# Low parts written over the raw blocks, and nine buffers for gathered rows

**Profiler page.** One profiled execution on the slowest core, in us unless ns is written; L12 is line 12 of the kernel. 1 busy time (PEld: TensorE's weight loads), 2 busy tenths in 40 slices (PEclk: granted clock), 3 DMA queues, 4 the chain that ended last, 5 costly groups with the idle time before them and its releaser, 6 DMA issues.

```text
span 2407.9 us, 36631 instructions
## 1 busy us (share of the span) xinstructions
PE 2247.6 (93%) x13843; PEld 1994.1 (83%) x13843; DVE 1813.1 (75%) x2242; ACT 940.3 (39%) x1031; POOL 1103.3 (46%) x618
## 2 busy tenths in 40 slices
PE   6989999899999998989898898989999999999998
PEld 5878778788899998989898898988877777877777
DVE  3555465544348899999877778875988989898888
ACT  4364454542243443343333333334333333333332
POOL 1020110111001877878887788774554545444441
PEclk9999999999999999999999999999999999999999
DMA  5453454549333569999999999999999999999996
GB/s 192 139 196 108 139 167 131 184 166 394 128 123 125 142 201 319 361 354 379 367 385 349 354 368 384 386 338 328 403 412 413 413 413 412 411 412 412 413 412 272
DMA packets 221521, 722.70 MB, mean 300 GB/s; under 512 B 55673, under 2 KB 105625, under 8 KB 154872
## 3 DMA queue, kind: packets, MB, share of 16 engines
q1 hardware_dynamic: 113872, 380.68, 42.2%
q0 software_dynamic: 87408, 318.89, 36.4%
q10 hardware_dynamic: 20151, 22.05, 2.7%
HBM read 679.70 MB, written 41.83 MB: 300 GB/s over the span
## 4 chain that ended last, share of the span: by engine, by line
PE 28%; DMA 24%; POOL 21%; DVE 16%; issue 9%; DVEq 1%; ACT 1%; SPq 1%; ACTq 0%; POOLq 0%
POOL g_dense L492 15%; DMA v_raw<-in_v_tab 9%; PE banks L1350 8%; PE banks L1352 8%; PE banks L1351 8%; DMA a_tile<-a_dense 8%; DVE h L1294 5%; POOL u_row L486 5%; DMA g_dense<-route,route_place 3%; DMA u_row<-in_u_tab,route_place 3%; DVE v_lo L1300 2%; DVE ring_lo L1300 1%; DVEq L849 1%; DVE u_lo L1212 1%; DMA a_dense<-gelu_out 1%
## 5 line engine op out<-in xcount | busy, mean ns | idle before, releaser
L492 POOL DMA_INDIRECT g_dense<-route,route_place x256 | 517.0, 2019 | 311.4 <-DVE route_place L1205 176.5
L1352 PE MATMUL banks<-xT_hi,u_lo 128*128 128x256 f32 x2048 | 591.3, 289 | 0.0
L529 POOL DMA_INDIRECT v_row<-in_v_tab,route_place x128 | 340.5, 2660 | 385.1 <-DVE h L1294 366.3
L1352 PEld LDWEIGHTS banks<-xT_hi,u_lo 128*128 128x128 f32 x2048 | 405.6, 198 | 0.0
L1254 DVE CUSTOM_DVE_ANT_0 u_row<-u_row,banks 128x2048 f32<-128x2048 f32 x128 | 292.0, 2284 | 105.5 <-DMA u_row<-in_u_tab,route_place 102.8
L871 DVE TENSOR_TENSOR ring_lo<-raw,ring_hi 128x2048 fp32r<-128x2048 f32 x72 | 164.9, 2291 | 218.0 <-ACT ring_hi L556 217.6
L1294 DVE SCALAR_TENSOR_TENSOR h<-v_row,w_values,h 128x2048 f32<-128x2048 f32 x128 | 300.2, 2345 | 0.7
L1350 PE MATMUL banks<-xT_hi,ring_hi 128*128 128x256 f32 (+1 forms) x768 | 234.6, 305 | 21.5 <-DVE u_lo L1212 21.5
L1351 PE MATMUL banks<-xT_lo,ring_hi 128*128 128x256 f32 (+1 forms) x768 | 233.3, 304 | 0.0
L790 ACT ACTIVATE gelu_out<-gelu_out 128x256 f32<-128x256 f32 x128 | 53.4, 417 | 433.9 <-DVE gelu_out L1246 433.8
L1350 PE MATMUL banks<-v_hi,w_hi 128*128 128x512 f32 x512 | 202.0, 395 | 18.9 <-DVE v_lo L1300 18.8
(11 more groups left out here) (265 smaller groups left out, 5443.1 us busy)
## 6 DMA issues: line engine op xcount, KB each, us to landing
v_raw<-in_v_tab SPq DMA_DIRECT2D x128, 1024.0 KB, 14.8
u_raw<-in_u_turned SPq DMA_DIRECT2D x64, 1024.0 KB
raw<-in_u_turned SPq DMA_DIRECT2D x64, 1024.0 KB, 6.9
raw<-in_w_in SPq DMA_DIRECT2D x160, 256.0 KB, 3.5
raw<-in_w_out SPq DMA_DIRECT2D x64, 256.0 KB, 4.3
g_dense<-zeros POOLq DMA_DIRECT2D x16, 1024.0 KB, 29.0
raw<-in_w_pq SPq DMA_DIRECT2D x64, 256.0 KB, 3.7
a_dense<-gelu_out ACTq DMA_DIRECT2D x128, 128.0 KB
```

The source lines that it names most:

```text
L492: pool.indirect_dma_start(out=places, out_offset=bass.IndirectOffsetOnAxis(ap=routeU[:, t, 2, j:j + 1], axis=0), in_=route[:, t, 0, j:j + ...
L529: pool.indirect_dma_start(out=vrow[k % NVB][:, :], out_offset=None, in_=rows, in_offset=bass.IndirectOffsetOnAxis(ap=routeU[:, NT - 1, 1, ...
L1352: return MM(out, l1, h2, start=False, stop=last)
```

**Timings so far.**

| what | value |
|---|---|
| median of three runs | 2410.3 us (2409.66 to 2417.13) |
| the profiled execution | 2409.49 us |
| its span in the profile | 2407.9 us |
| PE busy | 2247.6 us (93%) |
| DVE busy | 1813.1 us (75%) |
| ACT busy | 940.3 us (39%) |
| POOL busy | 1103.3 us (46%) |
| HBM traffic over the span | 300 GB/s |

**Task.**

```python
def peer_block(xb, w_pq, sub_keys, u_tab, v_tab):
    ...
    g = jax.nn.softmax(best, axis=-1)
    u = jnp.take(u_tab, eidx, axis=0)
    a = jax.nn.gelu(jnp.einsum('thkd,td->thk', u, xb).astype(jnp.float32))
    vv = jnp.take(v_tab, eidx, axis=0)
    return jnp.einsum('thk,thkd->td', (g * a).astype(xb.dtype), vv)
```

**Modification.** The low part of a block is written into the buffer that held the raw block, in all four slots, and the separate buffers for low parts go. The next raw block of a slot is therefore loaded when TensorE has finished the step that read the slot, and no longer when the low part has been computed. The four freed places become four more buffers for gathered rows, nine in all.

```diff
--- before.py
+++ after.py
@@ -91,7 +91,7 @@
 TD = SEQ
 N_SCATTER = TD // P * PH * TOPK
 SLOTS = PH * TOPK
-NVB = 5
+NVB = 9
 VS = 4
 LAG = 4
 
@@ -258,8 +258,8 @@
         vraw = [at("v_raw0", WK + 32, [P, D])[:, :], at("v_raw1", WK + 40, [P, D])[:, :],
                 at("v_raw2", MX + 24, [P, D])[:, :], at("v_raw3", MX + 32, [P, D])[:, :]]
         vH = [ringH[:, 0, :], ringH[:, 1, :], at("v_hi2", 0, [P, D], F32R)[:, :], at("v_hi3", 8, [P, D], F32R)[:, :]]
-        vL = [ringL[:, 0, :], ringL[:, 1, :], at("v_lo2", 16, [P, D], F32R)[:, :], at("v_lo3", 24, [P, D], F32R)[:, :]]
-        vrow = [at(f"v_row{i}", kb, [P, D]) for i, kb in enumerate((WK + 24, 32, 40, 80, 88))]
+        vL = [at(f"v_lo{i}", kb, [P, D], F32R)[:, :] for i, kb in enumerate((WK + 32, WK + 40, MX + 24, MX + 32))]
+        vrow = [at(f"v_row{i}", kb, [P, D]) for i, kb in enumerate((WK + 24, 32, 40, 80, 88, 64, 72, 16, 24))]
         wval = at("w_values", WK + 48.5, [P, SLOTS])
 
         psum = ctx.enter_context(nc.psum_tensor("banks", [P, 8, 512], F32))
@@ -406,7 +406,7 @@
                     v_routes(it * 2 + par, par)
                     for q in range(2):
                         s = 2 * par + q
-                        sp.wait_ge(lo_done, it * VS + (s + BASE_V - 1))
+                        sp.wait_ge(split_used, it * VS + (s + BASE_V - 1))
                         v_weights(it * VS + s, s)
             sp.wait_ge(row_used, SLOTS)
             sp.dma_start(y_rows[NT - 1], hh[:, NT - 1, :]).then_inc(y_out, 16)
```

**After the run.** Change in run time: +0.98%.

The kernel takes 2438.32 us with the change (median of 4 runs, 2433.22 to 2442.84) against 2409.98 us before (4 runs, 2406.98 to 2417.13): a ratio of 1.0098, 95% interval 1.0068 to 1.0129, slower. The profiled execution took 2439.2 us, its span is 2437.6 us.

A forecast was written before the change was run, and what follows sets the result against it. DMA bandwidth was taken to bound the second table's stage, TensorE and VectorE following closely. Most of the later reload's delay would be absorbed; 0.14 us a step over 124 steps adds 18 us, giving 2428 us, between 2403 and 2475.

The forecast's parts named there:

- bandwidth sets the pace: Second table's stage, about 1,665 to 2,400 us: DMA engines carry 413 GB/s with no idle share; TensorE and VectorE follow closely.
- more buffers for rows buy nothing: Second table's stage: additions wait only 0.5 us for rows in 550 us, so more buffers buy nothing by themselves.
- The way to a faster kernel: Second table's stage: needed transfers land sooner, nine buffers keep DMA busy, a third of TensorE's 37 us waiting goes; 2398 us; chance faster 0.15.
- landing times fall and take up most of the delay: Second table's stage: fewer blocks in flight share the bandwidth, so landing falls from 15.1 us; about 11 us are enough.
- the routes count as well as the blocks: Second table's stage: routes, landing in 16.2 us, have to fall likewise; the product waiting for them holds up VectorE.
- The remainder of 0.14 us a step: Second table's stage: the part of the later reload's delay not absorbed, 0.14 us a step over 124 steps, 18 us.
- a loop (landing, copy, addition, subtraction, step): Loop over four slots, second table's stage: 15.1, 1.92, 2.35, 2.28 and 5.6, in all 27.2 us against 23.2 available.

**Why the prediction was right, and the size of one term.**

The prediction was 2428 us, slower with a chance of 0.60; the kernel went from 2409.98 to 2438.32 us, 28.3 us longer (interval of the ratio 1.0068 to 1.0129, that is 16 to 31 us).

**The main cause.** SyncE waits for the end of TensorE's step ahead of each reload of a raw block, where it waited for the low part before, and the routes (the tokens' weights, which VectorE multiplies) stand behind that wait in the same queue. With this one wait moved and nothing else of the change, the kernel took 2438.26 us, a ratio of 1.0081 (1.0051 to 1.0111). When VectorE waits for the routes and TensorE stalls, neither blocks nor routes are issued until the step has ended, and the DMA engines, which set the pace, run dry: 400 GB/s in place of 412 from 1750 to 2300 us, which is 16 us of 550. One such place with the change: TensorE stood idle for 2.3 us behind late routes, SyncE then issued nothing for 9.3 us (1951.6 to 1960.9), and the rate fell to 345 GB/s in the next 10 us. It takes both parts to be late. With the routes issued one block earlier and the blocks late the ratio was 1.0007 (0.9983 to 1.0030) at 411 GB/s; with the routes late and the blocks early it was 1.0022 (0.9998 to 1.0046) at 412 GB/s.

**That bandwidth sets the pace**: held. In the kernel before every 10 us from 1750 to 2300 us ran at 409 to 419 GB/s with a DMA share of 1.00 to 1.04, while TensorE was idle for 30 of the 550 us and VectorE for 61. Of eight kernels, the four that ran at 411 or 412 GB/s over these 550 us (that before, and those with routes or blocks issued early) lie within 0.4% of the kernel before; the four at 399 to 405 are 0.7 to 1.0% longer. The Trainium skill, page "DMA: Bandwidth & Descriptors", section "Specifications", states a fabric ceiling of 435 GB/s; the 412 GB/s of these traces lie under it.

**That more buffers for rows buy nothing**: held. With five buffers in place of nine the changed kernel took 2432.99 us, a ratio of 1.0070 (1.0044 to 1.0095) against 1.0098 (1.0068 to 1.0129). The additions waited 0.5 us for rows before and 0.4 us after. The way to a faster kernel that the prediction named, nine buffers that keep the engines busy, did not come about: the rate is 400 GB/s with nine and 402 with five.

**That landing times fall and take up most of the delay**: held. Blocks landed after 9.2 us in place of 15.1 (1900 to 1960 us), where the prediction asked for about 11, and routes after 10.2 in place of 16.2. That the routes count as well as the blocks held more strongly than it was put: they are one of the two parts without which there is no loss.

**The remainder of 0.14 us a step, 18 us in all**: about right in size, but put without a row that gives it, so that the nearness is in part luck. From the fifth low part, the first of a reloaded block, to the last, a step took 5.80 us before and 5.93 with the change: 0.13 us a step, 16 us over 123 steps. With five buffers and the later wait the whole kernel became 0.70 or 0.81% longer, 17 or 20 us. The prediction took the remainder as what stays of a loop (landing, copy, addition, subtraction, step) that is too long on average, and did not say how it was shared between blocks and routes. With the landing of 9.2 us that loop is some 21 us and fits into four steps; more than half of what the rate lost came in single places where a stall of TensorE held back the whole of SyncE's queue, six stretches of 10 us under 380 GB/s against none before. Late blocks alone cost nothing measurable.

**The other 10 us.** Two pieces that are not in the sum make the whole longer than 18 us; they are seen in the two profiled executions, whose spans differ by 29.7 us. That with the change reached the end of the first table's stage some 6 us later than that before (the last low part of the first slot starts at 1635.9 and 1629.9 us). The same point lies at 1635.5 us in the kernel with the blocks late and the routes early, whose time does not differ from before, so it isn't counted to the change. From there to the end of the span it is 778.0 us before and 801.7 us after, 23.7 us longer: 16 from the fifth to the last low part of the second table, and 9 from the first to the fifth (41.5 us in place of 32.9), less 1 in the rest. In that stretch the four extra gathers are issued (1668.5 to 1674.7 us) around the first routes that are reloaded, and VectorE waits 14.1 us for these routes in place of 8.8.

**What is left open.** Whether the extra gathers cost these 9 us is argued and not shown. For it speaks that the same wait is 14.0 us with nine buffers and early routes, and 6.4 to 9.2 us in three kernels with five buffers and the later wait on blocks. The times point the same way, 0.28% (1.0098 against 1.0070) and 0.31% (1.0038, 1.0020 to 1.0057, against 1.0007, 0.9983 to 1.0030), some 7 us each, but in both pairs the intervals overlap. With the four gathers held back until the fourth low part, the wait was 8.6 us again but a later one of 10.9 us came in its place, and the time stayed (2437.55 us). Against it speaks that the same stretch took 40.8 us with five buffers and late routes, in the profile of the longest of ten executions of that kernel.

**What to carry to other kernels.**

In a stage that transfers bound, be wary of a wait of the issuing queue that hangs on the engine which the transfers feed: where the small transfers that this engine needs next stand behind the wait too, a short stall is followed by a dry queue. The wait alone did no harm here (1.0007 with the routes issued ahead of it). Before a reload is tied to a later event, look at what else stands behind the same wait in program order; here a reordering of the issue, routes one block ahead, gave back the rate (411 in place of 399 GB/s) at no cost in room. Falling landing times and unchanged lists of waits can go with a slower kernel: read the rate over the stretch, and the stretches of 10 us in which it dips. And a run whose time stays the same does not show that a cost is absent: look in its trace whether the wait that was to go has only moved.

**What the runs showed of the hardware.**

In one place of the kernel with the change TensorE stood idle for 2.3 us for a low part, and in the 10 us around it its granted clock was 0.83: matmuls of 128x512 took 0.43 us each, the lower of its two levels (1.2 and 2.4 GHz), then 0.23 again. The Trainium skill, page "TensorE: Matmul & The Clock Gate", section "Part 1: The HAM clock gate", says that the gate passes half of the pulses when the array was not busy and all of them once it is; the trace agrees, with 0.43 against 0.23 us. Such falls occur in the kernel before as well (one from 1700 to 2380 us) and in the kernels with only the blocks or only the routes late, where the rate from 1750 to 2300 us held at 411 or 412 GB/s; with the routes late the granted clock over these 550 us was 0.98, as with the change, and a step took 5.89 us against 5.88 before. By themselves they cost little in this stage, which transfers bound.

Fewer blocks in flight were enough for the full rate than the kernel before keeps: 2.5 blocks at 412 GB/s before, and with blocks late and routes early 93 x 9.9 / 550 = 1.7 at 411 GB/s; with both late and five buffers, 91 x 8.8 / 550 = 1.5 at 399.
